# Cached key and value pages of a decoder step: one key to a partition, or two

**Profiler page.** One profiled execution on the slowest core, in us unless ns is written; L12 is line 12 of the kernel. 1 busy time (PEld: TensorE's weight loads), 2 busy tenths in 40 slices (PEclk: granted clock), 3 DMA queues, 4 the chain that ended last, 5 costly groups with the idle time before them and its releaser, 6 DMA issues.

```text
span 3522.0 us, 40104 instructions
## 1 busy us (share of the span) xinstructions
PE 3288.6 (93%) x12031; PEld 1667.9 (47%) x12031; DVE 2601.9 (74%) x5430; ACT 848.4 (24%) x1757; POOL 2065.0 (59%) x1620
## 2 busy tenths in 40 slices
PE   8999799898888866899999999999999999999988
PEld 5676464444443434344444444444444444444443
DVE  3444774567877854688888888888888788888795
ACT  2333550344434464111111111111111111111121
POOL 0000100288888888577777777776777677777550
PEclk9999899999999987999999999999999999999999
DMA  4000723588888986899999999999999999999871
GB/s 151 28 32 15 297 102 108 156 210 217 219 218 225 228 219 188 313 407 406 406 404 393 404 405 404 405 390 407 406 403 404 397 391 406 403 405 394 333 262 61
DMA packets 410785, 1023.25 MB, mean 291 GB/s; under 512 B 94077, under 2 KB 130270, under 8 KB 407010
## 3 DMA queue, kind: packets, MB, share of 16 engines
q0 software_dynamic: 221184, 604.27, 47.3%
q1 hardware_dynamic: 175314, 394.70, 32.1%
q10 hardware_dynamic: 14096, 22.02, 1.8%
HBM read 972.06 MB, written 48.77 MB: 290 GB/s over the span
## 4 chain that ended last, share of the span: by engine, by line
POOL 22%; DMA 19%; issue 9%; DVE 6%; PE 2%; ACT 0%; DVEq 0%; ACTq 0%; POOLq 0%
DMA u<-in_peer_u,idx_all 19%; POOL v L2303 12%; POOL u L2295 11%; DVE u L2313 2%; DVE facc L2341 2%; PE e_b L2461 1%; DVE k_room L2241 1%; PE q_banks L2226 0%; PE e_b L2226 0%; PE e_b L2449 0%; DVE wq L2341 0%; DVE ln_st L1155 0%; DVE w_room L1168 0%; DVE w_room L2534 0%; DVE w_room L2505 0%
## 5 line engine op out<-in xcount | busy, mean ns | idle before, releaser
L2295 POOL DMA_INDIRECT u<-in_peer_u,idx_all x576 | 731.7, 1270 | 397.4 <-DVE act L2313 255.7
L2313 DVE CUSTOM_DVE_ANT_0 u<-u,xb 128x1024 f32<-128x1024 f32 x576 | 705.6, 1225 | 300.0 <-DMA u<-in_peer_u,idx_all 286.2
L2194 PE MATMUL e_b<-wq 128*128 128x512 f32 x2048 | 900.1, 592 | 0.0
L2303 POOL DMA_INDIRECT v<-in_peer_v,idx_all x576 | 694.6, 1206 | 206.8 <-issue 178.2
L1906 POOL DMA_INDIRECT gate_scratch<-e_room,slot_of x384 | 612.5, 1595 | 160.7 <-issue 118.4
L2194 PEld LDWEIGHTS e_b<-wq 128*128 128x128 f32 x2048 | 379.2, 190 | 429.0 <-issue 429.0
L2226 PE MATMUL q_banks<-w_room,e_room 128*128 128x512 f32 x1024 | 455.6, 598 | 15.5 <-DVE k_room L2241 7.8
L2226 PE MATMUL e_b<-w_room,e_room 128*128 128x512 f32 x1024 | 451.7, 594 | 2.5 <-DVE k_room L2241 2.5
L2341 DVE SCALAR_TENSOR_TENSOR facc<-v,w,facc 128x1024 f32<-128x1024 f32 x317 | 406.4, 1282 | 1.6
L2341 DVE SCALAR_TENSOR_TENSOR wq<-v,w,wq 128x1024 f32<-128x1024 f32 x254 | 325.7, 1282 | 0.5
L2226 PEld LDWEIGHTS q_banks<-w_room,e_room 128*128 128x128 f32 x1024 | 195.7, 192 | 266.2 <-issue 246.9
(11 more groups left out here) (421 smaller groups left out, 3714.8 us busy)
## 6 DMA issues: line engine op xcount, KB each, us to landing
wq<-in_peer_u SPq DMA_DIRECT2D x128, 512.0 KB
w_room<-in_peer_v SPq DMA_DIRECT2D x128, 512.0 KB
w_room<-in_cache_v SPq DMA_DIRECT2D x144, 256.0 KB
w_room<-in_cache_k SPq DMA_DIRECT2D x128, 256.0 KB
gate_scratch<-zeros SPq DMA_DIRECT2D x24, 1024.0 KB, 26.8
wq<-gate_scratch SPq DMA_DIRECT2D x96, 256.0 KB
u<-in_cache_k SPq DMA_DIRECT2D x60, 256.0 KB
xb<-in_cache_k SPq DMA_DIRECT2D x60, 256.0 KB
```

The source lines that it names most:

```text
L2194: last = pe.matmul(AQ[c % 2][:, 0:DT], UT[c % 2][:, k, :], x1Td[:, k, :], start=(k == 0), stop=(k == KC - 1))
L2295: pool.indirect_dma_start(u[x % NU], None, a["peer_u"], bass.IndirectOffsetOnAxis(ap=idx_all[:, t, h, j:j + 1], axis=0)).then_inc(s_u[x % ...
L2303: pool.indirect_dma_start(v[y % NV], None, a["peer_v"], bass.IndirectOffsetOnAxis(ap=idx_all[:, t, h, j:j + 1], axis=0)).then_inc(s_v[y % ...
L2313: dve.tensor_tensor_reduce(u[x % NU], u[x % NU], xb[t % 2][:], 1.0, 0.0, ALU.mult, ALU.add, act16[k % 2][:, j:j + 1]).then_inc(s["ufree"], 1)
```

**Timings so far.**

- time, median of 3 runs: 3522.78 us (3519.4 to 3525.8)
- profiled execution: time / span: 3523.91 / 3522.0 us
- TensorE busy, whole span: 3288.6 us (93%)
- GpSimd busy, whole span: 2065.0 us (59%)
- 683.0 to 1416.0 us: TensorE / GpSimd busy, of 733.0 us: 604.61 / 612.55 us
- the same stretch: mean busy share of the DMA engines, bytes moved: 0.84, 215 GB/s
- 1421.6 to 3500.0 us: TensorE busy, of 2078.4 us: 2041.70 us
- the same stretch: mean busy share of the DMA engines, bytes moved: 0.98, 379 GB/s
- line 1906, GpSimd's scatter: count, busy, mean: 384, 612.5 us, 1595 ns

**Reference program.**

```python
past_k = cache_k[l][page_table].reshape(bd, past, ATTN_HEADS, 2, QK_DIM)
past_v = cache_v[l][page_table].reshape(bd, past, ATTN_HEADS, V_DIM)

def diff_attention(q, k, v, q_pos, k_pos, lam):
    s = jnp.einsum('bqhmd,bkhmd->bhmqk', q, k).astype(jnp.float32) * (QK_DIM ** -0.5)
    mask = k_pos[None, :] <= q_pos[:, None]
    p = jax.nn.softmax(jnp.where(mask, s, -jnp.inf), axis=-1)
    w = (p[:, :, 0] - lam * p[:, :, 1]).astype(v.dtype)
    return jnp.einsum('bhqk,bkhd->bqhd', w, v)
```

**Change tried.** A page is read with two neighbouring keys to a partition, so 64 partitions with 4 KB each instead of 128 with 2 KB. The even page of a pair lands in partitions 0 to 63, the odd one in 64 to 127, and each fills both of the pair's two slots of the buffer. Slot and partition thus hold another key than before, in the same way for keys and values. A slot now holds keys of both pages, so a key page's load waits, once for each pair, until both old slots of the pair are transposed.

```diff
+def two_keys(cache, page):
+    return cache[bass.ds(page * PAGE, PAGE), :].rearrange("(p two) d -> p (two d)", two=2)
+
+
+def half_of(room, n):
+    own = slice(n % 2 * (P // 2), (n % 2 + 1) * (P // 2))
+    return room[own, n // 2 * 2:n // 2 * 2 + 2, :].rearrange("p two d -> p (two d)")
...
                     for n in range(GP):
                         at = (g - 1) * GP + n
                         page = sp.value_load(pt[0:1, at:at + 1], min_val=0, max_val=a["cache_k"].shape[0] // PAGE - 1)
-                        sp.dma_start(early[g - 1][:, n, :], a["cache_k"][bass.ds(page * PAGE, PAGE), :]
-                                     ).then_inc(s_early, 16)
+                        sp.dma_start(half_of(early[g - 1], n), two_keys(a["cache_k"], page)).then_inc(s_early, 16)
...
             if r < NG:
-                sp.wait_ge(s["ktp"], i * NPG + r * GP + n + 1)
+                if n % 2 == 0:
+                    sp.wait_ge(s["ktp"], i * NPG + r * GP + n + 2)
...
-                    sp.dma_start(dst[:, n, :], src[bass.ds(page * PAGE, PAGE), :]).then_inc(done, 16)
+                    sp.dma_start(half_of(dst, n), two_keys(src, page)).then_inc(done, 16)
```

**Predicted.** The prediction took GpSimd's 384 scatters to bound the page-reading stage. It counted 0 from page waits and -2 us for less-delayed scatters and a quieter next stage: 3522.8 - 2 = 3521 us, between 3508 and 3532.

**Effect.** Slower: a run takes 0.66% more time than it did.

The changed kernel is slower: 3546.21 us (median of 4 runs, 3545.38 to 3547.53) against 3523.77 us (median of 4), 22.4 us more, a ratio of 1.0066 with a 95% interval of 1.0052 to 1.0080. The profiled execution's span grew from 3522.0 to 3543.3 us, and all of it lies ahead of the third stage: TensorE starts it at 1443.15 us instead of 1420.89, 22.3 us later.

The account below looks back on a forecast made before the run.

Parts of the forecast that it names:

- GpSimd's scatters end the stage: Page-reading stage, about 690 to 1410 us: 384 GpSimd scatters in a row, median 1548 ns, end it, not the pages.
- every effect of the change behind the scatters: At the stage's barrier: shorter page waits only widen TensorE's 12.78 us of idle; counted as 0 on the path.
- fewer and larger pieces make the transfers cheaper: Page loads: 64 pieces of 4 KB instead of 128 of 2 KB shorten at most TensorE's page waits, 28.2 us together.
- its sum: Whole kernel: 0 from page waits, -2 us for less-delayed scatters and a quieter next stage; 3522.8 - 2 = 3521 us.
- The strongest rival: Page loads into half the partitions: page waits treble, adding 56.4 us, 12.8 hidden; 3566 us; slower by over 0.2%: 0.16.
- the three waits for pages: TensorE's waits in the page-reading stage, taken as the longest: 13.2, 8.1 and 6.9 us, 28.2 us together.
- the chance of 0.16 for a slower kernel: Whole kernel: chance 0.16 of being slower by over 0.2%, against 0.57 for within 0.2%.
- The rival towards a faster kernel: GpSimd's scatters: 47 ns mean excess from DMA traffic vanishes, 18 us, about 3505 us; faster by over 0.2%: 0.27.
- a pair of pages now waits for both old ones: Key page loads: half the waits for a free page go, a pair's first waits for both old pages; no cost counted.
- The slack of 12.78 us: TensorE's idle before the next stage, between 1408.76 and 1420.89 us; would hide 12.8 us of slower pages' 56.4 us.

**Why the prediction was wrong.**

The main cause, stated outright: a page that lands in 64 partitions is dearer than one that lands in 128, in two ways, and each of them can move the barrier by itself. First, its issue takes SyncE 477 ns instead of 333, 73 us more over the 504 pages of the stage. About as much SyncE work added to the kernel before (76 us, as repeated reads of page numbers), with nothing else changed, cost 22.2 us (3545.63 against 3523.47), which is the size of the change's own 22.4 (3546.21 against 3523.77). Second, its pieces take longer: 247 ns on average for 4 KB, where two pieces of 2 KB took 212 before and a piece of 4 KB into 128 partitions takes 165. With constant page numbers, so that SyncE no longer reads the page table and mostly waits for free buffers, the 64 partitions cost 56.0 us (3584.56 against 3528.57).

The two act mainly on two different paths to the same barrier. With the SyncE work alone the scatters ended at 1414.09 us (1415.84 before), and TensorE's and ScalarE's path through the pages at 1436.83 instead of 1408.76. With the changed layout and constant page numbers it was the other way round: the scatters ended at 1474.49 us, the path through the pages at 1423.24. In the changed kernel both are late by about as much, the scatters by 21.2 us (1436.99) and the pages by 23.5 (1432.30). When the last 48 of its 384 scatters were left out, the third stage still started at 1437.70 us, 16.8 us later than in the kernel before, so the pages' path holds most of the delay without them. How much of that path's own delay comes from the issue and how much from slower pieces stays open. So does whether SyncE's slower pace keeps the transfers from piling up; that the scatters end 37.5 us later without its reads suggests it.

Point by point:

- The prediction read from the barrier that GpSimd's scatters end the stage. That was right for the kernel before (TensorE idle 12.78 us at the barrier) and for the one after (11.49 us).
- It then put every effect of the change behind the scatters, which would keep their pace. This is the step that failed first. A scatter's median stayed at 1548 ns, but the last one started at 1435.4 us instead of 1414.3. The waits for earlier scatters to land grew from 0.6 to 8.2 us, and to 38.8 where SyncE no longer read the page table; the scatters' own transfers share the DMA engines with the pages. The other gaps between scatters grew from 118.4 to 135.8 us; the profile names no cause for those.
- It held that fewer and larger pieces make the transfers cheaper. Kernels with 4 KB pieces were indeed faster than the same ones with 2 KB pieces, by 39.5 us when a page went to one half of the partitions and by 41.3 us when it went to every second one. But the pieces themselves were hardly cheaper: 247 ns for one of 4 KB against 2 x 123 in the halves, 220 against 2 x 116 in every second partition. What fell was SyncE's issue, from 598 to 477 and from 605 to 483 ns, some 61 us over 504 pages. And leaving 64 of the 128 partitions out cost more than that gave back, 62.8 us with 2 KB pieces in halves (3585.74 against 3522.95); the prediction had it at 0 in its sum.
- The strongest rival, that half of the partitions take the pieces more slowly, was named, with waits that treble and 3566 us. Direction and kind were right: the three waits for pages that it started from grew from 28.2 to 65.8 us, 2.3 times. They were not quite the longest, as a fourth had 7.4 us; all nine together went from 58.0 to 129.3 us. But slower pieces were one of two causes, and with SyncE's numbers below already in the trace the chance of 0.16 for a slower kernel was too low.
- SyncE's issue was not in the sum at all. The trace of the kernel before had both numbers: a store of 64 partitions by 4 KB took SyncE 477 ns where a page took 333, and SyncE's waits for free buffers were 67.5 us between 700 and 1280 us, less than the extra 73 us. After the change they were 28.8 us.
- The rival towards a faster kernel took the scatters' mean, 47 ns over their median, for an effect of DMA traffic. With the busier DMA engines of the changed kernel the mean did not rise but fell, from 1595 to 1583 ns: what grew was the gaps between scatters.
- That a pair of pages now waits for both old ones was rightly counted as nothing: alone, in the kernel before, it gave 3523.95 us against 3522.40.
- The slack of 12.78 us of TensorE's idle time that was to absorb slower pages was real but too small: the path through the pages came 23.5 us later. Not all of it was slack either, as TensorE still idled 2.31 us at the barrier where the pages' path set the end. Without the last head's scatters the two layouts lay 30.3 us apart (3544.13 and 3513.84).

Which 64 partitions a transfer reaches matters less here than that it reaches 64. With every second partition instead of one half, 4 KB pieces fell from 247 to 220 ns on average and from 215 to 159 in the median, but the time only by 9.7 us (to 3536.52 us); SyncE's issue was 483 ns there too. The Trainium skill, on the page "SBUF — State Buffer", section "Door 1: The DMA port swizzle", states that partitions 0 to 63 reach only 8 of the 16 ports of that memory, and 64 to 127 the other 8. The trace agrees as far as the pieces go: they are slowest in one half, and most of them recover when the same bytes are spread over all partitions; the ports themselves are not in the trace. The page "DMA: Bandwidth & Descriptors" of the Trainium skill, section "Rules for kernel authors", says that two transfers to disjoint halves of the partitions serialize, and advises one transfer to 128 partitions instead. The changed kernel with constant page numbers fits that: its packets filled 1.05 of the DMA engines' time at 223 GB/s, where one transfer to 128 partitions moved 217 GB/s at 0.82.

Why the issue itself takes longer stays open. The size of the piece does not explain it: with 64 partitions it was 477 to 483 ns for 64 pieces of 4 KB and 598 to 605 for 128 of 2 KB, against 333 for 128 pieces of 2 KB in 128 partitions and 347 for 128 of 4 KB in 128 partitions (the loads of the third stage).

**What to carry to other kernels.**

Before a transfer is reshaped, price three things from the trace: the time that the issuing queue takes for one in the new shape (another transfer of that shape often stands somewhere in the same trace), that queue's waits for free buffers as its spare time, and the duration of pieces that go to as many partitions. In this kernel a load to all 128 partitions was worth its smaller pieces. An engine that seems to end a stage at its own pace may still depend on the resource that the change loads more, here the DMA engines that its scatters share. And look at the second-latest path to a barrier as well: here it came only 7.1 us before the scatters, and the change delayed it by 23.5.

**What the hardware showed unexpectedly.**

The issue of a transfer on SyncE's queue took 333 ns for 128 partitions with one piece each, 477 for 64 with one piece, and 598 to 605 for 64 with two, with hardly any spread in the changed kernels (minimum and median of nearly every group of loads agree to 1 ns). In the changed kernel even a load of 8 rows in the same queue, which the change does not touch, took 514 ns instead of 362. Without the reads of the page table between them, the loads to 64 partitions took 597 ns in the median (465 at the least) and those to 128 partitions 368 to 430 (327 at the least). So the time of an issue also depends on what stands around it.

Relieving the issuing queue made the changed kernel slower by 38 us (3584.56 against 3546.21). GpSimd's waits for its scatters to land rose from 8.2 to 38.8 us, and its last scatter ended 37.5 us later; that the transfers, no longer spaced out by their queue, held up the scatters of another one is the likeliest reading, but was not isolated.
